# Modulation vectors as rows through DRAM, and a split first output tile, in a one-core DiT layer

### What is the reference?

```python
mod = jax.nn.silu(c) @ w_ada[i] + b_ada[i]            # (1024) @ (1024, 6144), in float32
sh1, sc1, ga1, sh2, sc2, ga2 = jnp.split(mod, 6)
h = rmsnorm(x, g_mix_pre) * (1 + sc1) + sh1           # 1024 tokens x 1024
a, gt = jnp.split(h @ w_in + b_in, 2)
u = depthwise_conv(a * sigmoid(gt), w_dw, b_dw)       # 31 taps
y = silu(layernorm(u, ln_g, ln_b)) @ w_out + b_out
x = x + ga1 * rmsnorm(y, g_mix_post)
tokens = rmsnorm(x, g_ffn_pre) * (1 + sc2) + sh2
f = grouped_moe(tokens, ...)                          # 16 experts, 2 for each token
x = x + ga2 * rmsnorm(f, g_ffn_post)
```

### Which lines change?

The partition sum is now two matmuls with a column of ones as the weights, which give one row of 1024 (`total`), a half at a time through one PSUM bank. DVE copies each half to SBUF (`summed_row`), a DMA stores it to DRAM, another loads it back as eight values for each partition, DVE adds the bias and scales it (`row_of`), and the finished vector is stored and later loaded broadcast to all partitions. The diagonals, their matmuls and their evacuations are gone. The convolution's ring of matrices has 8 slots in place of 10. For the first output tile the silu's table is loaded ahead by a small activation, and silu, high part and low part are done in two halves of four column blocks, the matmuls waiting for each half.

```diff
-MSLOTS = 10
+MSLOTS = 8
 # SyncE, in quarter q: at the end, and inside the next quarter
+            def store_total(q, h):
+                sp.wait_ge(total_done, ONE + 2 * q + h + 1)
+                sp.dma_start(mod_raw[q:q + 1, 512 * h:512 * h + 512], total_row[0:1, h, :]).then_inc(raw_stored, 16)
+            def load_total(q):
+                sp.wait_ge(raw_stored, 32 * q + 32)
+                sp.dma_start(modc[:, q, :], mod_raw[q].rearrange("(p k) -> p k", k=KT)).then_inc(modc_loaded, 16)
+            def store_row(q):
+                sp.wait_ge(vcol_done, q + 1)
+                sp.dma_start(mod_rows[q].rearrange("(p k) -> p k", k=KT), vcol[:, q, :]).then_inc(rows_stored, 16)
                 if q < NQ - 1:
                     load_bin(q + 1)
+                store_total(q, 0)
...
+            load_row(0)
...
+            load_row(1)
+            load_row(2)
 # GpSimd
-            diagonal(0)
-            diagonal(1)
             for j, ts_ in enumerate((slice(0, 1), slice(1, NT))):
-                if j == 1:
-                    diagonal(2)
-                    diagonal(3)
 # ScalarE
+            act.activation(gap_a[:, :], epsc[:, :], ACT.Silu)
+            def silu_first():
+                act.wait_ge(zt_done, 1)
+                for h in range(2):
+                    for k in range(4 * h, 4 * h + 4):
+                        last = act.activation(s_full[:, k, :], ps[:, PZ + h, P * (k % 4):P * (k % 4) + P], ACT.Silu,
+                                              bias=col[:, 6, k:k + 1], scale=col[:, 5, k:k + 1])
...
+                    hi = act.activation(s_hi[:, 0, 4 * h:4 * h + 4, :], s_full[:, 4 * h:4 * h + 4, :], ACT.Copy)
+                    hi.then_inc(sh_done if h == 1 else sh_first, 1)
-            silu_tile(0, 0)
-            for j in range(4):
-                act.wait_ge(brow_tr, j + 1)
-                dst = rows[:, j, :] if j < 3 else h2[:, 0, :]
-                b0 = (PH, PR)[j % 2]
-                act.activation(dst, ps[:, b0:b0 + 2, :].rearrange("p b n -> p (b n)"), ACT.Copy).then_inc(rows_done, 1)
+            silu_first()
 # VectorE
+            def summed_row(q, h):
+                if q > 0:
+                    dve.wait_ge(raw_stored, 32 * q + 16 * h - 16)
+                dve.wait_ge(acc_row, 2 * q + (ONE + h + 1))
+                dve.tensor_copy(total_row[0:1, h, :], ps[0:1, MODB, :]).then_inc(total_done, 1)
             for k in range(4):
                 split_lo(1, k)
+            summed_row(0, 0)
             gate(0, NT - 1)
+            summed_row(0, 1)
             for q in range(1, NQ):
                 p = q - 1
-                column(p)
...
                 gate(q, NT - 1)
+                summed_row(q, 0)
                 convolved(p, QB - 1)
+                summed_row(q, 1)
...
                 if i == 4:
-                    dve.wait_ge(sh_done, 1)
-                    dve.tensor_tensor(s_lo[:, 0], ...)
+                    s_low_first(0)
+                if i == 5:
+                    s_low_first(1)
 # TensorE
-            def columns(q):
-                pe.wait_ge(acc_done, 2 * KT * q + (ONE + 2 * KT))
-                pe.wait_ge(modc_done, ONE + q)
-                for j in range(KT):
-                    last = pe.matmul(ps[:, MODB, 16 + j:17 + j], acc[:, bass.ds(j, P, step=KT)], ones[:, 0:1],
-                                     start=(j == 0), stop=True, skip_group_check=True)
-                last.then_inc(acc_col, 1)
+            def total(q, h):
+                pe.wait_ge(acc_done, 2 * KT * q + (ONE + 2 * KT - 1 + h))
+                pe.wait_ge(total_done, ONE + 2 * q + h)
+                pe.matmul(ps[0:1, MODB, :], ones[:, 0:1], acc[:, 512 * h:512 * h + 512],
+                          start=True, stop=True).then_inc(acc_row, 1)
-            columns(0)
+            total(0, 0)
+            total(0, 1)
             for q in range(1, NQ):
...
-                if q < NQ - 1:
-                    columns(q)
-                else:
+                total(q, 0)
+                if q == NQ - 1:
                     turn(q, 0)
                 conv(q - 1, QB - 1, range(CG, BG))
-            columns(NQ - 1)
+                total(q, 1)
             turn(NQ - 1, 1)
...
             turn_z(0)
-            for j in range(4):
-                pe.wait_ge(diag_done, j + 1)
...
-                for h in range(2):
-                    last = pe.matmul(ps[:, b0 + h, :], ones[:, :],
-                                     diag[:, j, 64 * h:64 * h + 64, :].rearrange("p j k -> p (j k)"),
-                                     start=True, stop=True)
```

More of the change, by code:

```diff
@@ L119, in dit_layer @@
         pre = seq("pre", [P, 2, 2 * CQ], F32)
+        total_row = seq("total_row", [1, 2, 512], F32)
         junk = at("junk", [P, D], F32, R1 + 28 * KB)
@@ L136, in dit_layer @@
         rows = seq("rows", [P, 3, D], F32)
-        diag = at("diag", [P, 4, P, KT], F32, R1 + 16 * KB)
         junk2 = at("junk2", [P, D], F32, R2 + 12 * KB)
@@ L155, in dit_layer @@
         gap_p = small("gap_p", [P, 1])
+        gap_a = small("gap_a", [P, 1])
         ssx = small("ssx", [P, NT])
@@ L163, in dit_layer @@
         sx = small("sx", [P, 2, 3])
-        vcol = small("vcol", [P, 3, KT])
+        vcol = small("vcol", [P, 4, KT])
         rwt = small("rwt", [P, KT, NE])
@@ L244, in dit_layer @@
         first_rows = nc.dram_tensor("first_rows", [2, P], F32).ap()
-        g3_rows = nc.dram_tensor("g3_rows", [P, D], F32).ap()
+        mod_raw = nc.dram_tensor("mod_raw", [4, D], F32).ap()
+        mod_rows = nc.dram_tensor("mod_rows", [4, D], F32).ap()
         ps = ctx.enter_context(nc.psum_tensor("ps", [P, 8, 512], F32))
@@ L284, in dit_layer @@
         acc_done = sem("acc_done")
-        acc_col = sem("acc_col")
+        acc_row = sem("acc_row")
+        total_done = sem("total_done")
+        raw_stored = sem("raw_stored")
+        modc_loaded = sem("modc_loaded")
         modc_done = sem("modc_done")
@@ L298, in dit_layer @@
         vcol_done = sem("vcol_done")
[L299 to L302, removed]
+        rows_stored = sem("rows_stored")
+        rows_loaded = [sem(f"rows_loaded{j}") for j in range(3)]
         stats_done = sem("stats_done")
@@ L310, in dit_layer @@
         zt_done = sem("zt_done")
+        s_first = sem("s_first")
+        sh_first = sem("sh_first")
+        sl_first = sem("sl_first")
         s_done = sem("s_done")
@@ L484, in _ @@
                         load_bdw(q)
+                    if n == 2 and q > 0:
+                        store_total(q - 1, 1)
+                    if n == 5 and q > 0:
+                        load_total(q - 1)
+                    if n == 14 and q > 0:
+                        store_row(q - 1)
                     if 1 <= q < NQ - 1 and n == 12:
@@ L495, in _, with load_row @@
                              w_out_t[:, 4 + 2 * h:6 + 2 * h, :]).then_inc(stage_loaded[h], 16)
+            store_total(NQ - 1, 1)
+            load_total(NQ - 1)
+            store_row(NQ - 1)
             sp.wait_ge(v_done, ONE + NQ * QB)
             sp.dma_start(bout_row[:, :], b_out[0:1, :].partition_broadcast(P)).then_inc(bout_loaded, 16)
+            sp.wait_ge(rows_stored, 16 * NQ)
+            def load_row(j):
+                sp.dma_start(rows[:, j, :], mod_rows[(0, 2, 1)[j]:(0, 2, 1)[j] + 1, :].partition_broadcast(P)
+                             ).then_inc(rows_loaded[j], 16)
+            load_row(0)
             h2_out = h2_rows.rearrange("(a i) d -> a i d", i=NT)
@@ L512, in _ @@
             load_xr(1, 1, True)
-            sp.wait_ge(rows_done, 4)
-            sp.dma_start(g3_rows, h2[:, 0, :]).then_inc(g3_stored, 16)
+            load_row(1)
+            load_row(2)
             with sp.Fori(0, NT // 2 - 1) as t:
@@ L590, in _ @@
             sp.wait_ge(pr_used, 12 * st + 4)
-            sp.dma_start(g3[:, :], g3_rows).then_inc(g3_loaded, 16)
+            sp.dma_start(g3[:, :], mod_rows[3:4, :].partition_broadcast(P)).then_inc(g3_loaded, 16)
             sp.wait_ge(all_scattered, 1)
@@ L608, in _ @@
         def _(pool):
-            for s_ in (acc_col, acc_done, conv_done, h2_tr, h2t_done, he_done, log_done, modc_done, rt_done, u_done, ut_tr, v_done, y0_done, y1_done):
+            for s_ in (acc_row, acc_done, conv_done, h2_tr, h2t_done, he_done, log_done, rt_done, total_done, u_done, ut_tr, v_done, y0_done, y1_done):
                 pool.sem_inc(s_, ONE)
@@ L706, in step @@
                     pool.tensor_tensor(h2[:, b, :], h2[:, b, :], rows[:, 2, :], ALU.add).then_inc(h2_done, 1)
-            pool.wait_ge(rows_done, 4)
+            pool.wait_ge(rows_loaded[2], 16)
             step(0, 0, False)
@@ L942, in _ @@
             split_wout(7)
+            act.activation(gap_a[:, :], epsc[:, :], ACT.Silu)
[5 more added lines that the diff above has]
+                                              bias=col[:, 6, k:k + 1], scale=col[:, 5, k:k + 1])
+                    if h == 1:
+                        last.then_inc(s_done, 1)
```

(55 more changed lines are left out.)

### Where does the old version spend its time?

How to read it: one execution, slowest core, us unless ns; L and a number is a source line. 1 busy time by engine, 2 the same in 40 slices (tenths; PEclk the granted TensorE clock), 3 DMA queues, 4 the chain that set the end, 5 groups by cost and what they waited for, 6 DMA issues and landing times.

```text
span 1026.6 us, 14493 instructions
## 1 busy us (share of the span) xinstructions
PE 842.6 (82%) x4137; PEld 705.3 (69%) x4138; DVE 576.9 (56%) x648; ACT 402.9 (39%) x524; POOL 400.3 (39%) x363
## 2 busy tenths in 40 slices
PE   0259999999999889999228999899999999989500
PEld 0148888988988858888226888787778778777400
DVE  2786534645554835444584787655444534557347
ACT  2240210202001255454205787565544544557342
POOL 3275023333334622222122567454444243346336
PEclk9959999999899989999558999999999999999855
DMA  8805343422421211215635999977665565574193
GB/s 311 326 2 176 107 159 72 141 76 57 159 72 32 95 69 62 77 66 212 273 111 204 340 357 361 371 278 293 240 224 215 191 258 211 194 266 159 42 360 141
DMA packets 50009, 188.85 MB, mean 184 GB/s; under 512 B 15793, under 2 KB 16433, under 8 KB 33585
## 3 DMA queue, kind: packets, MB, share of 16 engines
q1 hardware_dynamic: 43570, 168.42, 45.1%
q0 software_dynamic: 6400, 19.93, 5.4%
HBM read 171.02 MB, written 20.45 MB: 187 GB/s over the span
## 4 chain that ended last, share of the span: by engine, by line
PE 70%; DVE 8%; POOL 7%; issue 5%; DMA 4%; ACT 3%; SPq 1%; POOLq 1%; ACTq 0%; DVEq 0%
PE ps L1749 7%; PE ps L1711 6%; PE ps L1712 6%; PE ps L1713 6%; PE ps L1903 4%; PE ps L1927 4%; PE ps L1908 3%; PE ps L1904 3%; PE ps L1905 3%; PE ps L1906 3%; PE ps L1907 3%; PE ps L1929 3%; PE ps L1928 3%; PE ps L1798 3%; PE ps L1800 3%
## 5 line engine op out<-in xcount | busy, mean ns | idle before, releaser
L660 POOL TENSOR_TENSOR mx<-taps,eye 128x640 f32<-128x640 f32 x64 | 97.3, 1543 | 176.0 <-PE ps L1749 170.5
L1017 ACT ACTIVATE pr_hi<-raw_gu 128x1024 fp32r (+1 forms) x128 | 132.2, 1057 | 83.6 <-PE ps L1908 52.7
L1405 DVE TENSOR_TENSOR pr_lo<-raw_gu,pr_hi 128x1024 fp32r<-128x1024 f32 x96 | 115.5, 1245 | 63.9 <-ACT pr_hi L1017 63.4
L751 POOL TENSOR_TENSOR pr_lo<-raw_gu,pr_hi 128x1024 fp32r<-128x1024 f32 x32 | 78.6, 2457 | 138.7 <-ACT pr_hi L1017 131.9
L1711 PE MATMUL ps<-wi_hi,sp_hi 128*128 128x512 f32 x256 | 104.5, 408 | 0.1
L1712 PE MATMUL ps<-wi_lo,sp_hi 128*128 128x512 f32 x256 | 101.8, 398 | 0.0
L1713 PE MATMUL ps<-wi_hi,sp_lo 128*128 128x512 f32 x256 | 101.7, 397 | 0.0
L1402 DVE TENSOR_TENSOR pr_lo<-raw_d,pr_hi 128x1024 fp32r<-128x1024 f32 x48 | 66.1, 1410 | 62.7 <-ACT pr_hi L1011 62.7
L917 ACT ACTIVATE pre<-pre 128x256 f32<-128x256 f32 x32 | 13.3, 416 | 200.9 <-DVE pre L1242 200.9
L1011 ACT ACTIVATE pr_hi<-raw_d 128x1024 fp32r (+1 forms) x64 | 66.4, 1058 | 60.9 <-PE ps L1908 56.2
L1927 PE MATMUL ps<-pr_hi,het_hi 128*128 128x512 f32 x176 | 72.2, 410 | 15.1 <-DVE pr_lo L1402 6.8
(11 more groups left out here) (226 smaller groups left out, 1771.6 us busy)
## 6 DMA issues: line engine op xcount, KB each, us to landing
raw_d<-in_w_down SPq DMA_DIRECT2D x32, 1024.0 KB, 7.2
raw_gu<-in_w_gate SPq DMA_DIRECT2D x32, 1024.0 KB, 5.5
raw_gu<-in_w_up SPq DMA_DIRECT2D x32, 1024.0 KB, 6.9
ada_stage<-in_w_ada SPq DMA_DIRECT2D x64, 256.0 KB, 2.7
stage<-in_w_in SPq DMA_DIRECT2D x8, 1024.0 KB, 6.2
y_all<-y_rows SPq DMA_DIRECT2D x8, 1024.0 KB, 11.6
ada_first<-in_w_ada SPq DMA_DIRECT2D x3, 2048.0 KB, 17.0
xv<-in_x SPq DMA_DIRECT2D x4, 1024.0 KB, 15.5
```

Source lines behind the costliest of these rows:

```text
L1017: act.activation(pr_hi[:, slot_, :].rearrange("p (g n) -> p g n", g=2), raw_gu[:, bass.ds(q, 1), :, k, :].rearrange("p o g n -> p (o g) n" ...
L1405: dve.tensor_tensor(pr_lo[:, slot_, :].rearrange("p (g n) -> p g n", g=2), raw_gu[:, bass.ds(q, 1), :, k, :].rearrange("p o g n -> p (o g) ...
```

### How fast was the old version?

| | |
|---|---|
| median of three runs | 1027.32 us |
| profiled execution, its own time | 1028.46 us |
| its span in the trace | 1026.6 us |
| PE busy / DVE / ACT / POOL | 82% / 56% / 39% / 39% |
| granted TensorE clock, 361 to 364 us / 367 to 373 us | 0.50 / 1.00 |
| granted TensorE clock, 188 to 192 us / 192 to 196 us | 1.00 / 0.58 |
| silu's table load on ACT, at 363.18 us | 1.28 us |
| normalisation of the second tile on DVE, at 373.42 us | 0.81 us |
| two convolution groups after `columns`, at 261.58 us / before it, at 255.63 us | 4.61 us / 2.39 us |

### What did the forecast say?

PE sets the time through the quarters, then the chain of waits through the first output tile. Net 5.5 us there and 4 us at quarter ends sum to 9.5 us off: 1018 us, 80% range 1013 to 1024.

### Faster or slower?

The edit saved 0.95% of the run time.

The changed kernel took 1016.97 us (median of five runs, 1016.51 to 1021.17) against 1027.23 us for the kernel before beside it: 10.3 us less, ratio 0.9905 with a 95% interval of 0.9888 to 0.9921.

A forecast was written before the change was run, and what follows sets the result against it.

The forecast's parts named there:

- 5.5 us from the first tile: First output tile: 8 us less from convolution to first matmul, about 2.5 us back at the low clock, net 5.5 us.
- First tile, output matmuls about 8 us earlier: Last convolution to first output matmul: about 8.5 us in place of 16.5 us, 8 us less.
- These were forecast at 3.67 us and more: Before the first output matmul: diagonal matmuls and the wait for their evacuation go altogether, 3.67 us and more.
- The low clock gives 2.5 us back: First output matmuls: PE, nearly idle before, runs them at the 0.50 clock, about 2.5 us back.
- Quarter ends, 4 us gained net: Four quarter ends: 4 us lost at the first, 2, 2.7 and 3.5 us gained at the others, net 4 us.
- The two wide matmuls: Partition sum at quarter ends: two wide float32 matmuls take 1.8 us in place of 3.7 to 3.9 us of PE.
- the convolution groups would fill most of the wait for VectorE's copy: Last three quarter ends: groups fill most of the wait and no longer run at low clock; 2, 2.7, 3.5 us gained.
- The slower side, 1031 us: Quarter ends: SyncE's row wait holds back weight loads, PE idles, clock falls each time: 1031 us; slower 0.03.
- the later loads: Within the quarters: slices of w_ada come a few us later, which three PSUM banks of projection absorb.
- Eight ring slots: Convolution's ring of matrices: eight slots should suffice; no time was given for it.
- the later stages shift with the start: Stages after the first output tile: they shift with the start.

The follow-up runs named there:

- columns kept: Kernel after with the partition sums put back as columns, everything else as after: 1021.81 us, ratio 0.9953.
- three traces with columns: Kernel before; it with only the diagonals out and eight ring slots, 1024.87 us; kernel after with partition sums as columns, 1021.81 us.
- three with rows: Kernel after, 1016.97 us; the same profiled again, 1017.92 us; kernel after with first tile in one piece and no early table load, 1018.04 us.
- the two with two banks: Kernel after with a second PSUM bank for the first three second halves, 1009.10 us; that with first tile in one piece, late table load, 1013.77 us.
- the four traces with halves: Kernel after, 1016.97 us; profiled again, 1017.92 us; with partition sums as columns, 1021.81 us; with a second PSUM bank, 1009.10 us.
- the three with a whole tile: First tile in one piece, table load late: diagonals alone out, 1024.87 us; kernel after otherwise, 1018.04 us; with second PSUM bank, 1013.77 us.

### Why was the prediction right in its sum, and which of its steps missed?

**The outcome and its cause.** 1018 us was forecast and 1016.97 us measured, 10.3 us faster. The cause is that work left the path between the last convolution and the output tiles, which brought 5.8 us, and that the partition sums cost PE less, above all at the end of the last quarter, which brought 2.5 to 4.8 us. With the diagonals alone taken out the kernel took 1024.87 us (2.7 us less than the kernel before beside it, 1027.56 us). With the first tile's silu and its two parts done in halves and the table loaded early as well, it took 1021.81 us (3.1 us less again). With the row sums as well it took 1016.97 and 1017.92 us in two series, 4.8 or 3.9 us less again, or 4.5 and 2.5 us if each is taken as a gain over the kernel before of its own series (1027.23 and 1026.20 us).

That the sum came out so near is in part luck. Forecast were 5.5 us from the first tile and 4 us from the quarter ends. The medians with columns kept give the tile 5.8 us; the traces of the kernel after give it 7.4 us (22.4 and 14.9 or 15.0 us to the second tile's transposes) and the quarter ends 2.0 us in the mean of three traces with columns and three with rows. By the traces, two misses of 2 us cancelled.

**First tile, output matmuls about 8 us earlier: right, with one term too large and one left out.** The first output matmul came 7.8 us after the last convolution, forecast as 8.5, in place of 16.5. The terms show: the normalisation took 0.81 us and not 2.43 us once GpSimd's diagonals no longer ran beside it; the 1.28 us table load ran at 347.4 us, under the convolution; silu went in pieces of 1.50 us; and no diagonal matmuls stood before the output. These were forecast at 3.67 us and more. With only the diagonals out the matmul came 4.5 us earlier, of which 1.6 us is the normalisation and 0.2 us the transposes, so they were worth 2.7 us there. Not forecast was that the first tile's transposes would take 1.16 us in place of 1.97 us; they took 1.77 to 1.97 us in the three traces with columns, 1.16 us in the three with row sums in one bank, and 1.64 and 1.16 us in the two with two banks. The Trainium skill, "SBUF — State Buffer", section "SBUF: two separate sides", says that VectorE and GpSimd share one pair of ports as an exclusive lock; the trace agrees, with 2.43 us for the normalisation beside the diagonals and 0.81 us without.

**The low clock gives 2.5 us back: mis-sized for this kernel.** Between the first output matmul and the second tile's transposes the kernel before took 5.9 us and the kernel after 7.2 us, so 1.3 us was given back. The term is real: with only the diagonals out PE stood idle for 6.87 us before its first output matmul, and 2.2 us was given back. Its size varies from kernel to kernel, and not with the idle time: 1.3 to 2.4 us after 3.25 us of idle in the four traces with halves, 1.3 to 2.2 us after 6.87 us in the three with a whole tile.

**Quarter ends, 4 us gained net: two of four parts missed, and the size is not settled.** An end is counted here from a quarter's last projection matmul to the end of the next quarter's first tile, the fourth to the last convolution. The forecast was 4 us lost at the first end, then 2, 2.7 and 3.5 us gained. Over three traces with columns and three with rows the first end lost 3.7 us (mean 11.4 and 15.1 us), the second gained 0.1 us (15.2 and 15.1 us), the third 1.6 us (16.2 and 14.6 us) and the fourth 4.0 us (30.3 and 26.3 us). The two wide matmuls were priced at 1.8 us and took 2.04 us, 1.88 us back to back.

The step that failed is that the convolution groups would fill most of the wait for VectorE's copy. At the second end one group filled 2.5 us of it, and PE still stood idle for 2.31 us, at the third as well. The copy came after two low parts, which took 4.13 us while GpSimd worked, where four take 4.62 us at the first end without GpSimd, and after a gate that took 1.49 us in place of 0.41 us. The low parts took 4.13 us there in the kernel before too. An estimate from these rows: at the first end's pace the copy would have come 2.9 us earlier, before the group's end, and the wait would have been filled as forecast. No run tried it.

The sum of these traces' means is a gain of 2.0 us; the medians say 2.5 to 4.8 us. Part of the gap lies in the first tile, which from columns to rows in one bank is another 1.4 to 1.5 us shorter in the traces (16.4 to 14.9 and 15.0 us with halves, 20.1 to 18.6 us with a whole tile). Whether the row sums cause that is not shown: with rows in two banks it took 16.6 us. The rest is within what single traces vary by in stages that the change does not touch (3.1 us from the second tile to the end).

**The shared bank is what the change left lying.** With a second PSUM bank for three of the second halves the kernel took 1009.10 us, 7.9 us less than the changed kernel. The prediction had seen the wait at the first end and priced it well (4 us lost, 3.7 us measured), and took it for mostly filled at the others.

**The slower side, 1031 us, did not come about.** Its mechanism was SyncE's wait for the row holding back the loads and PE idling at every end. PE did idle at the first three ends, for 5.44, 2.31 and 2.31 us. But the stretches between the ends kept their 53.44 us to within a hundredth, so the later loads cost nothing there until the second bank made PE faster: then the stretches grew by 4.5 us, with waits for these loads. The clock fell after the idle time at the first end in every trace with one bank, at the second in one of three and at the third in none. Eight ring slots cost little that shows: the last 80 convolution instructions took 9.10 us before and after, and the group after a first half sum took 2.50 us where 2.39 us is usual.

**That the later stages shift with the start held within their scatter.** From the second tile's transposes to the end it was 648.1 us before and 646.1 and 648.4 us in two profiles after.

### What carries over to other kernels?

Before pricing an operation that is split in two through one buffer, look up what its reader has queued ahead of the read: here 1 us of PE work waited up to 5.4 us for a 0.67 us copy, and a bank of its own took 7.9 us off. Price what stands in that queue by its duration beside GpSimd if GpSimd works there: 4.13 us for two low parts against 4.62 us for four. Work that PE does while it would otherwise wait is not all waste: with the diagonal matmuls out the first output matmul came 4.5 us earlier, and 2.2 us of that went back in matmuls at the low clock. And size a gain of some microseconds by medians of kernels that differ in one part, since two traces of the same code differed by 2.9 us in the very stretches that were compared. Take such medians from one series: the kernel before alone moved by 1.4 us between series.

### What did the runs show of the hardware?

The granted clock fell while PE was never idle, after matmuls of one column. Windows of the kernel before at two quarter ends, during the column sums and after them (window, length, busy us and instructions of PE, PEld, DVE, ACT and POOL, granted clock, DMA share, GB/s):

```profile
189.30:193.10 3.80, 3.80 (x18) 3.80 (x18) 3.80 (x3) 0.00 (x0) 2.52 (x2) 0.94 0.86 258
193.10:196.90 3.80, 3.80 (x21) 3.80 (x22) 0.14 (x1) 0.00 (x0) 1.27 (x1) 0.61 0.91 323
257.90:261.60 3.70, 3.70 (x19) 3.70 (x17) 3.70 (x3) 0.00 (x0) 2.58 (x2) 0.91 0.76 246
261.60:266.20 4.60, 4.60 (x22) 4.60 (x23) 0.30 (x1) 0.00 (x0) 1.27 (x1) 0.50 0.92 349
```

At the third end, after 3.7 us of one-column matmuls, the clock was at its lower level, 0.50 of full speed or 1.2 GHz, for the next 4.6 us, and two convolution groups took 4.61 us. In the kernel after, where one float32 matmul of 512 columns stands in the same place, the same groups took 2.50 us, and with two banks no window of 4 to 8 us around the quarter ends was below 1.00. Four of them:

```profile
124.00:128.00 4.00, 4.00 (x19) 3.31 (x18) 3.99 (x6) 0.00 (x0) 0.00 (x0) 1.00 0.01 5
128.00:134.00 6.00, 6.00 (x33) 5.04 (x32) 0.00 (x0) 0.00 (x0) 0.00 (x0) 1.00 0.91 345
192.00:196.00 4.00, 4.00 (x18) 2.97 (x17) 2.88 (x4) 0.00 (x0) 2.23 (x2) 1.00 0.23 52
260.00:264.00 4.00, 4.00 (x19) 3.31 (x18) 1.22 (x3) 0.00 (x0) 0.57 (x1) 1.00 0.66 230
```

The Trainium skill, "TensorE: Matmul & The Clock Gate", section "What's actually happening", says that a hardware monitor sets the clock by how busy PE has been of late. The fall after the idle 5.44 us of the kernel after, whose next matmul took 1.87 us in place of 1.02 us, agrees with that; in the rows above PE is shown as busy all through and the clock fell all the same, and for them the measurement decides.

The clock's fall also differs between executions of the same code: at the second quarter end the second half of the row sum took 1.83 us in one profile of the kernel after and 1.02 us in the other, after the same 2.31 us of idle time, and that end took 16.2 and 14.6 us.
